# Two attention and recurrence blocks on one core: the first weights and the first norm reordered, and six edits further on

## The chip, the cores and the metric

The kernel runs on one core of a Trainium2 chip. The metric is the device time of one launch, in microseconds (us), lower is better. The core has TensorE (PE, matmuls; PEld is its weight load), VectorE (DVE), ScalarE (ACT), GpSimd (POOL) and SyncE (SP), each working through its own instructions in order and waiting on semaphores.

## The reference, cut to what matters

One sequence of 512 tokens of width 1024 goes through two blocks in float32. The lines that the change touches are these:

```
mod = c @ w_ada + b_ada;  shift, scale, gate = split(mod, 3)
h = x * rsqrt(mean(x*x) + eps) * g_pre * (1 + scale) + shift
proj = h @ w_in                        # queries, keys, values, gates
kc, vc = compress_blocks(k, v)         # overlapping windows + position, a small MLP
...                                    # three attentions, gated
y = (sigmoid(m_a) * (o_a @ w_o_nsa) + sigmoid(m_b) * (o_b @ w_o_swa)) @ w_out
x = x + gate * rms_norm(y, g_post)
# second block: a gated short convolution, an mLSTM, a final rms_norm of the whole
```

## The kernel before

**Layout.** Activations lie with the features on the 128 partitions and the tokens along the free side: `res`, `xhi`, `xlo` are 8 tiles (k = 0 to 7) of 128 x 512. Each float32 product is made of three matmuls, high by high, low by high, high by low, where the high part is the value rounded to `fp32r` and the low part is the rest. So every weight chunk (128 x 2048, 1 MB) that lands in `raw[h]` is split: ACT writes `whi` in two halves (`chunk_lands_and_splits`, line 404), POOL subtracts and writes `wlo` in four pieces (`low_parts`, line 331, `s_lo`). Two chunks are in flight; SP asks for the next chunk once all four low pieces of the one before in that buffer are done.

**The beginning.** SP asks for x, then for the eight rows `ada_w[k]` of the scale and shift weights, with chunk 0 ahead of row 1 and chunk 1 ahead of row 4. ACT squares x, VectorE adds the squares, PE sums over the features (line 454), ACT takes the root (`norm_root_act`, 468), VectorE the reciprocal (475), PE spreads it over the partitions into `aux[2]` (483). Then ACT splits chunk 0, copies the spread into `rstd`, and POOL multiplies each x tile by it (`x_hat`, 361). VectorE makes scale and shift of row k (`shift_and_scale`, two multiply-accumulates over 1024 columns each, line 1375, then 1377 and 1378). ACT applies both to a tile twice, once in float32 and once rounded (1037, 1038), and the low part is taken by VectorE for k < 3 (`low`, 1383) and by POOL for the others (`x_low`, 366). A tile k is ready for PE at `s_xlo` k + 1.

**First projections.** `first_projects` is a list by hand of (chunk, k): chunk 0 for k = 0 to 3, then a mixture. Each entry is six matmuls of 512 columns. Chunk 0 gives the raw compressed keys and values, chunk 1 the first keys. Then come the gate columns, `compress(2, ...)`, `project(3)`, `compress(4, ...)`, `project(5)` and so on.

**Compression input.** Once chunk 0's first half is projected, VectorE adds the position terms (`compression_input`, 1434, eight instructions), ACT rounds (1056), VectorE fills a border (1440) and subtracts (1442); `compress` waits for that. ACT splits chunk 3 ahead of the rounding. `copy_out` takes keys out of PSUM: ACT first (`keys_high_parts`, 1051), VectorE then (1404); `project(5)` may not write its PSUM tile until `copy_out(3)` has emptied it.

**Middle.** The output projections (`wo_tile`, then `w_out_tile`) write PSUM tiles that VectorE or ACT empties; a new tile waits until its bank was emptied. VectorE meanwhile sums the gate weights over partitions (`lane_sums`), PE totals them (line 831), then comes the norm of y (`n1`), and a loop over k: `stt` (1645) and `tt` (1647) make the new residual, ACT rounds it (1173), VectorE takes the low part (`low_u`, 1640), and PE starts the convolution's projections on tile k.

**End.** The last norm (`n4`) is spread twice, to `aux[3]` for ACT's copy that POOL uses, and to `aux[2]` for VectorE.

## Time and profile before

| what | value |
|---|---|
| median of 3 runs | 1523.7 us (1522.71 to 1528.69) |
| the profiled execution, its own time | 1522.71 us |
| its span, first to last instruction | 1521.0 us |
| PE, PEld busy | 97%, 87% |
| DVE, POOL, ACT busy | 48%, 39%, 35% |
| chain that ended last | PE 89%, DVE 5%, issue 2%, POOL 2%, ACT 1% |
| mean granted clock of PE | 0.995 |

The own time is 1.7 us above the span and 1.0 us under the median. Busy time is a share of the span; an engine is counted busy while its instructions execute, so a PE that is 97% busy can still be running slower matmuls in some stretch.

### The profile page before, as it was taken

The numbers are of one execution on the slowest core, as the hardware profiler recorded it, in microseconds if no ns is written. First come the engines' busy times: TensorE is split into PE (matmuls) and PEld (weight loads), VectorE is DVE, ScalarE is ACT, GpSimd is POOL, SyncE is SP. The second block draws the span as 40 slices with busy tenths as digits, with TensorE's granted clock in tenths as the row PEclk, the third lists the DMA queues.
The fourth block names the chain that finished last, engine by engine and source line by source line (L and its number), as shares of the span: only waits on it lengthen the run. The fifth ranks groups of instructions, "written<-read, shape, count | busy, mean of one in ns | idle before, by whom it ended". The sixth has DMA issues, their size and how long they took to land.

```text
span 1521.0 us, 24675 instructions
## 1 busy us (share of the span) xinstructions
PE 1481.1 (97%) x9414; PEld 1330.0 (87%) x9414; DVE 733.2 (48%) x1550; ACT 529.5 (35%) x947; POOL 600.1 (39%) x488
## 2 busy tenths in 40 slices
PE   5999999999999899999999999999999999999997
PEld 3778888888877899999999999998888889889886
DVE  6646666667667743324324221343623533352364
ACT  5544434443424432232232223333323322332333
POOL 5763132321354253353443444434333343433331
PEclk9999999999999999999999999999999999999998
DMA  9341111111344122322322222232222132212211
GB/s 375 112 138 56 56 57 53 61 49 56 111 154 151 56 88 83 107 83 83 110 83 83 90 92 95 83 98 66 83 88 90 62 110 83 89 63 83 84 56 56
DMA packets 23509, 139.76 MB, mean 92 GB/s; under 512 B 3353, under 2 KB 3353, under 8 KB 7586
## 3 DMA queue, kind: packets, MB, share of 16 engines
q1 hardware_dynamic: 18624, 128.46, 23.8%
q10 hardware_dynamic: 4834, 10.60, 2.1%
q8 instruction: 35, 0.57, 0.2%
q14 instruction: 16, 0.13, 0.0%
HBM read 136.93 MB, written 2.11 MB: 91 GB/s over the span
## 4 chain that ended last, share of the span: by engine, by line
PE 89%; DVE 5%; issue 2%; POOL 2%; ACT 1%; DMA 0%; DVEq 0%; POOLq 0%; ACTq 0%
PE lin L416 74%; PE aux L969 3%; PE aux L770 2%; PE aux L715 1%; PE aux L941 1%; PE aux L416 1%; POOL w_lo L331 1%; PE aux L773 1%; PE lin L715 1%; PE aux L747 1%; PE aux L483 1%; DMA residual<-x_t 0%; PE aux L950 0%; POOL x_lo L366 0%; PE aux L454 0%
## 5 line engine op out<-in xcount | busy, mean ns | idle before, releaser
L331 POOL TENSOR_TENSOR w_lo<-w_raw,w_hi 128x512 fp32r<-128x512 f32 x448 | 577.9, 1321 | 894.6 <-ACT w_hi L404 894.6
L416 PE MATMUL lin<-x_hi,w_hi 128*128 128x512 f32 (+2 forms) x2056 | 555.4, 324 | 12.0 <-DVE x_lo L1383 5.3
L416 PE MATMUL lin<-x_lo,w_hi 128*128 128x512 f32 (+2 forms) x2056 | 549.2, 322 | 0.0
L416 PE MATMUL lin<-x_hi,w_lo 128*128 128x512 f32 (+2 forms) x2056 | 548.9, 321 | 0.0
L416 PEld LDWEIGHTS lin<-x_hi,w_hi 128*128 128x128 f32 x2056 | 340.4, 189 | 44.3 <-issue 7.4
L416 PEld LDWEIGHTS lin<-x_hi,w_lo 128*128 128x128 f32 x2056 | 340.1, 189 | 29.7
L416 PEld LDWEIGHTS lin<-x_lo,w_hi 128*128 128x128 f32 x2056 | 339.3, 188 | 27.0 <-issue 1.0
L404 ACT ACTIVATE w_hi<-w_raw 128x1024 fp32r<-128x1024 f32 x224 | 223.9, 1049 | 116.3 <-PE lin L416 112.3
L1090 ACT ACTIVATE prob<-prob,neg_max 128x31 f32<-128x31 f32 (+6 forms) x128 | 60.2, 471 | 131.1 <-DVE neg_max L1520 131.1
L1665 DVE TENSOR_TENSOR conv_in<-conv_c_gate,lin 128x272 f32<-128x272 f32 (+1 forms) x30 | 11.6, 427 | 187.9 <-PE lin L416 187.9
L416 PE MATMUL lin<-mix,w_hi 128*128 128x512 f32 x256 | 80.6, 396 | 0.2 <-DVE mix L1865 0.2
L1191 ACT ACTIVATE squares<-conv_tanh 128x528 f32<-128x528 f32 x16 | 10.3, 645 | 159.1 <-DVE conv_tanh L1683 159.1
L416 PEld LDWEIGHTS lin<-mix,w_hi 128*128 128x128 f32 x256 | 48.0, 188 | 12.2 <-issue 0.6
L416 PE MATMUL lin<-conv_lo,w_hi 128*128 128x272 f32 (+1 forms) x256 | 52.1, 285 | 0.0
L416 PE MATMUL lin<-conv_hi,w_lo 128*128 128x272 f32 (+1 forms) x256 | 52.1, 285 | 0.0
L416 PE MATMUL lin<-conv_hi,w_hi 128*128 128x272 f32 (+1 forms) x256 | 52.1, 285 | 0.0
L416 PE MATMUL lin<-mix,w_lo 128*128 128x512 f32 x128 | 50.6, 395 | 0.0
L1907 DVE TENSOR_TENSOR residual<-residual,lin 128x512 f32<-128x512 f32 x32 | 22.0, 686 | 56.7 <-PE lin L416 56.6
L1801 DVE TENSOR_TENSOR qk_T<-u_rstd,lin 128x512 f32<-128x512 f32 x16 | 11.0, 688 | 67.0 <-PE lin L416 67.0
L1520 DVE TENSOR_REDUCE neg_max<-prob 128x1 f32<-128x31 f32 (+6 forms) x128 | 40.5, 378 | 1.1
L770 PE MATMUL aux<-values,prob_T 128*128 128x64 f32 x320 | 41.0, 275 | 0.0
L1799 DVE TENSOR_TENSOR v_T<-u_rstd,lin 128x272 f32<-128x272 f32 (+1 forms) x32 | 12.3, 426 | 59.2 <-PE lin L416 59.2
(346 smaller groups left out, 1878.7 us busy)
## 6 DMA issues: line engine op xcount, KB each, us to landing
w_raw<-wstream SPq DMA_DIRECT2D x112, 1024.0 KB, 4.7
ada_shift_scale<-w_ada SPq DMA_DIRECT2D x8, 1024.0 KB, 20.3
ada_gate<-w_ada_gate ACTq DMA_DIRECT2D x4, 1024.0 KB, 5.7
residual<-x_t ACTq DMA_DIRECT2D x1, 2048.0 KB, 9.1
out_t<-residual ACTq DMA_DIRECT2D x6, 256.0 KB, 2.9
residual<-x_t SPq DMA_DIRECT2D x1, 1280.0 KB, 7.4
neg_m<-row_store ACTq DMA_DIRECT2D x4, 256.0 KB, 3.2
e_m<-row_store ACTq DMA_DIRECT2D x4, 256.0 KB, 3.2
```

Of the source, the lines that this page charges most:

```text
L331: eng.tensor_tensor(wlo[h][:, cols], raw[h][:, cols], whi[h][:, cols].bitcast(F32), ALU.subtract).then_inc(s_lo, 1)
L404: a.activation(whi[h][:, cols], raw[h][:, cols], ACT.Copy).then_inc(s_hi, 1)
L416: ins = t.matmul(o, w[half][:, c0:c0 + P], x(k, t0, cnt), start=(n == 0), stop=(n == 3 * kts - 1))
L483: ins = t.matmul(aux[bank + b][:, o:o + ln], rcol[0:ln, j:j + 1].to_broadcast([ln, P]), ident[0:ln, 0:ln], start=True, stop=True)
L715: ins = eng.matmul(out, q_parts[:, x, e, qs], part, start=(part is high), stop=(part is low))
L747: eng.transpose(b[0][:, P * j:P * j + P], prob[:, P * j:P * j + P], ident[:])
L770: eng.matmul(o[:, DH * (x + 1):DH * (x + 2)], prob_T[:, 512 * x + P * j:512 * x + P * j + P], v_of(tile, j, e), start=(j == 0), stop=(j == i))
L773: ins = eng.matmul(o[:, 3 * DH:4 * DH], prob_T[:, 1152 + P * j:1152 + P * j + P], v_of(V_B, i - 1 + j, e), start=(j == js[0]), stop=(j == 1))
L969: ins = eng.matmul(h_bank(x)[:, t0:T1], v_part[0:ln, j, fs], a_part[0:ln, j, t0:T1], start=(j == 0 and p == 0), stop=(j == NST - 1 and p = ...
L1090: ins = act(probs[e][:, p0:p1], probs[e][:, p0:p1], ACT.Exp, bias=nmaxs[:, e, x:x + 1], accum_out=prob_ss[:, e, x:x + 1])
L1520: ins = eng.tensor_reduce(nmaxs[:, e, x:x + 1], prob[:, p0:p1], AX.X, ALU.max, negate=True)
L1907: tt(res[:, j, META:T2], res[:, j, META:T2], out_bank(j), ALU.add).then_inc(s_mlo_out, 1)
```

## The change

It has these parts.

1. SP asks for chunk 0 ahead of row 0 and for chunk 1 ahead of row 2.
2. ACT splits chunk 0 ahead of the root; POOL makes all four low pieces of chunk 0 ahead of `x_hat`.
3. VectorE multiplies tile 0 by the spread itself, out of `aux[2]`; ACT copies the spread into `rstd` only behind its work on tile 0, and splits chunk 1 there (it was behind tile 2). POOL makes `x_hat` for k = 1 to 7, in another order among its other pieces. ACT's float32 copy of a tile uses `aux[3 - k % 2]`, as `aux[2]` is still read.
4. `first_projects` goes by k, chunk 0 and chunk 1 in turn.
5. Compression input: ACT rounds ahead of splitting chunk 3; VectorE's border fill no longer waits for the rounding.
6. Output projections use two pairs of banks in turn (`wo_bank`), and the next stage four (`out_bank`).
7. Gate totals are made in two halves around the norm of y, and the norm's squares are totalled without the last addition.
8. `low_u(k - 1)` goes between `stt` and `tt` of tile k.
9. The last norm is spread once; VectorE waits for ACT's copy of it.

```diff
@@ sync
-                if k in (1, 4):
-                    h = k // 4
+                if k in (0, 2):
+                    h = k // 2
                     eng.dma_start(raw[h][:], wstream[h, :, :]).then_inc(raw_full[h], 16)
                 eng.dma_start(ada_w[:, k, :], w_ada[k, :, :]).then_inc(s_ada[k], 16)
@@ gpsimd
-            low_parts(0, 0, pieces=[0])
+            low_parts(0, 0)
             eng.wait_ge(s_rstd, 1)
-            for k in range(3):
-                x_hat(k)
-            low_parts(0, 0, pieces=[1])
+            x_hat(1)
+            low_parts(1, 1, pieces=[0])
+            x_hat(2)
+            low_parts(1, 1, pieces=[1])
             x_hat(3)
-            low_parts(0, 0, pieces=[2])
             x_hat(4)
-            low_parts(0, 0, pieces=[3])
+            low_parts(1, 1, pieces=[2])
+            x_low(3)
             x_hat(5)
-            x_low(3)
-            low_parts(1, 1, pieces=[0])
+            x_low(4)
+            low_parts(1, 1, pieces=[3])
             x_hat(6)
-            x_low(4)
-            low_parts(1, 1, pieces=[1])
+            x_low(5)
             x_hat(7)
-            x_low(5)
-            low_parts(1, 1, pieces=[2])
             x_low(6)
-            low_parts(1, 1, pieces=[3])
             x_low(7)
@@ banks
         def wo_bank(k, x):
-            return aux[x] if k == 1 else lin[x][:, 0, :]
+            return aux[x] if k % 2 else lin[x][:, 0, :]
@@ tensor
-                for c, k in ([(0, k) for k in range(4)] + [(1, 0), (0, 4), (1, 1), (1, 2), (0, 5), (1, 3), (1, 4), (0, 6), (1, 5)]
-                             + [(0, 7), (1, 6), (1, 7)]):
+                for k, c in itertools.product(range(KD), range(2)):
...
-                        if c > 1 or m:
-                            eng.wait_ge(s_wo_out, j - 1)
-                        else:
-                            eng.wait_ge(s_wo_out, x + 1)
+                        eng.wait_ge(s_wo_out, j - 3)
...
-                return group(eng, (j // 2) % 2, (j % 2) * P, 256, KD, lin_outs(j % 2, TB1),
+                return group(eng, (j // 2) % 2, (j % 2) * P, 256, KD, [(out_bank(j), TB1[0])],
...
-                eng.wait_ge(s_out_out, j - 1)
+                if j >= 4:
+                    eng.wait_ge(s_out_out, j - 3)
...
-            for c in range(N_GATE):
+            def gate_total(c):
                 eng.wait_ge(s_gate_sum, c + 1)
                 for j in range(2):
-                    ins = eng.matmul(aux[0][:, 2 * c + j:2 * c + j + 1], gate_acc[:, c, P * j:P * j + P], ones[:, 0:1],
+                    ins = eng.matmul(aux[c // 2][:, 2 * c + j:2 * c + j + 1], gate_acc[:, c, P * j:P * j + P], ones[:, 0:1],
                                      start=True, stop=True)
-            ins.then_inc(s_gate_tot, 1)
-            norm_total_pe(eng, n1, TB1, KD)
+                return ins
+            eng.wait_ge(n1.added, KD - 2)
+            total_columns(eng, ssum, TB1, lambda j: aux[2], last=False)
+            gate_total(0)
+            eng.wait_ge(n1.squared, KD)
+            total_columns(eng, sq[:, (KD - 1) % 2, :], TB1, lambda j: aux[2], first=False).then_inc(n1.total, 1)
+            gate_total(1).then_inc(s_gate_tot, 1)
             norm_spread_pe(eng, n1, TB1)
+            gate_total(2)
+            gate_total(3).then_inc(s_gate_tot, 1)
...
-            norm_spread_pe(eng, n4, TB1, bank=3)
             norm_spread_pe(eng, n4, TB1)
@@ scalar
+            chunk_lands_and_splits(eng, 0)
             norm_root_act(eng, n0, TB1, D)
-            chunk_lands_and_splits(eng, 0)
-            eng.wait_ge(n0.spread, 1)
-            act(rstd[:, 0:T1], aux[2][:], ACT.Copy).then_inc(s_rstd, 1)
-            eng.dma_start(res[:, :, 0:META], meta_t).then_inc(s_x, 16)
-            eng.wait_ge(s_rstd, 1)
...
-                if k == 2:
+                if k == 0:
+                    act(rstd[:, 0:T1], aux[2][:], ACT.Copy).then_inc(s_rstd, 1)
+                    eng.dma_start(res[:, :, 0:META], meta_t).then_inc(s_x, 16)
                     chunk_lands_and_splits(eng, START["proj"] + 1)
...
             chunk_lands_and_splits(eng, START["proj"] + 2)
+            compression_input_high(0)
             chunk_lands_and_splits(eng, START["proj"] + 3)
-            compression_input_high(0)
...
-            act(rstd[:, 0:T1], aux[3][:], ACT.Copy).then_inc(s_rstd, 1)
+            act(rstd[:, 0:T1], aux[2][:], ACT.Copy).then_inc(s_rstd, 1)
@@ vector
             shift_and_scale(0, lambda: norm_invert_dve(eng, n0, TB1))
-            for k in range(1, KD):
+            eng.wait_ge(n0.spread, 1)
+            tt(res[:, 0, META:T2], res[:, 0, META:T2], aux[2][:], ALU.mult).then_inc(s_xhat, 1)
+            shift_and_scale(1, lambda: low(0))
+            for k in range(2, KD):
                 shift_and_scale(k)
                 if k <= LOW_DVE:
                     low(k - 1)
...
-                eng.wait_ge(s_cin_hi, src + 1)
+                eng.wait_ge(s_cin, src + 1)
                 own.up(ts(cin_parts[src][:, :, 0, 2 * NC:64], cin[:, :, 0, 0:64 - 2 * NC], 0.0, None, ALU.mult))
                 own.settle()
+                eng.wait_ge(s_cin_hi, src + 1)
...
             norm_invert_dve(eng, n1, TB1)
+            post_gate(0)
...
+                if k == KD // 2:
+                    post_gate(1)
                 own.up(stt(aux[3][:], m_a[:, k, :], gpost[:, k:k + 1], aux[2][:], ALU.mult, ALU.mult))
+                if k:
+                    low_u(k - 1)
                 own.settle()
                 tt(res[:, k, META:T2], res[:, k, META:T2], aux[3][:], ALU.add).then_inc(s_x1, 1)
-                if k:
-                    low_u(k - 1)
...
-            eng.wait_ge(n4.spread, 2)
+            eng.wait_ge(n4.spread, 1)
+            eng.wait_ge(s_rstd, 2)
```

`post_gate(half)` waits for that half of the gate totals, adds the bias to four columns and multiplies four columns of `g_post`: two short VectorE instructions, each followed by a wait for its own end.

## Rows read from the trace of the kernel before

**Rows 1.** The page, part 1: busy us, share of the span, instructions.

```profile
PE 1481.1 (97%) x9414; PEld 1330.0 (87%) x9414; DVE 733.2 (48%) x1550; ACT 529.5 (35%) x947; POOL 600.1 (39%) x488
```

**Rows 2.** Timeline, PE, beginning: start us, us, instruction, count [idle before it, releaser].

```profile
23.96 0.77 PE L416 MATMUL lin<-x_hi,w_hi 128*128 128x512 f32 x1 [4.45 <-DVE x_lo L1383]
24.53 0.63 PE L416 MATMUL lin<-x_lo,w_hi 128*128 128x512 f32 x1
24.95 0.63 PE L416 MATMUL lin<-x_hi,w_lo 128*128 128x512 f32 x1
...
58.04 0.38 PE L636 MATMUL aux<-w_hi,cmp_in_hi_lo 128*126 128x256 f32 x1 [2.14 <-DVE cmp_in_hi_lo L1442]
```

**Rows 3.** The chain that ended last, beginning: start us, us, what.

```profile
73.93 11.39 PE lin L416 x48
```

**Rows 4.** Timeline, VectorE, beginning.

```profile
23.13 0.69 DVE L1383 TENSOR_TENSOR x_lo<-aux,x_hi 128x512 fp32r<-128x512 f32 x1 [1.50 <-ACT x_hi L1038]
...
41.00 0.26 DVE L1378 TENSOR_SCALAR scale_c<-mod,small_inputs 128x1 f32<-128x1 f32 x1
...
55.79 2.20 DVE L1442 TENSOR_TENSOR cmp_in_hi_lo<-cmp_in,cmp_in_hi_lo 128x992 fp32r<-128x992 f32 x1
58.02 2.80 DVE L1404 TENSOR_TENSOR keys_lo_twice<-aux,keys_hi_twice 64x512 fp32r<-64x512 f32 x4
...
62.89 3.05 DVE L1434 TENSOR_TENSOR cmp_in<-lin,small_inputs 64x248 f32<-64x248 f32 x8
```

**Rows 5.** Timeline, ScalarE, beginning.

```profile
16.90 0.27 ACT L468 ACTIVATE rstd_columns<-aux,eps 128x4 f32<-128x4 f32 x1 [4.45 <-PE aux L454]
17.06 1.99 ACT L404 ACTIVATE w_hi<-w_raw 128x1024 fp32r<-128x1024 f32 x2
19.55 0.60 ACT L1027 ACTIVATE rstd<-aux 128x512 f32<-128x512 f32 x1 [0.49 <-PE aux L483]
...
21.58 0.78 ACT L1037 ACTIVATE aux<-residual,mod,scale_c 128x512 f32<-128x512 f32 x1 [1.43 <-POOL residual L361]
...
54.23 1.02 ACT L1056 ACTIVATE cmp_in_hi_lo<-cmp_in 128x992 fp32r<-128x992 f32 x1
55.16 2.38 ACT L1051 ACTIVATE keys_hi_twice<-aux 64x512 fp32r<-64x512 f32 x4
```

**Rows 6.** Timeline, GpSimd, beginning.

```profile
44.03 1.31 POOL L366 TENSOR_TENSOR x_lo<-tmp,x_hi 128x512 fp32r<-128x512 f32 x1
```

**Rows 7.** DMA issues of 2 to 2.6 us: count, KB, us to landing.

```profile
ada_shift_scale<-w_ada SPq DMA_DIRECT2D x1, 1024.0 KB, 10.7
w_raw<-wstream SPq DMA_DIRECT2D x1, 1024.0 KB, 12.7
```

**Rows 8.** Timeline, SP, beginning.

```profile
1.91 0.48 SPq L312 DMA_DIRECT2D ada_shift_scale<-w_ada  x1
2.43 0.64 SPq L311 DMA_DIRECT2D w_raw<-wstream  x1
```

**Rows 9.** Timeline, PE, middle.

```profile
455.83 0.50 PE L416 MATMUL lin<-y_hi,w_hi 128*128 128x512 f32 x1 [0.47 <-ACT merge_a L1167]
...
497.93 0.81 PE L416 MATMUL lin<-x_hi,w_hi 128*128 128x272 f32 x2 [3.93 <-DVE x_lo L1640]
```

**Rows 10.** Timeline, ScalarE and VectorE, middle.

```profile
490.83 1.28 ACT L468 ACT_TABLE_LOAD   x1
...
496.94 0.93 DVE L1640 SCALAR_TENSOR_TENSOR x_lo<-residual,small_inputs,x_hi 128x528 fp32r<-128x528 f32 x1
...
503.31 0.76 DVE L1640 SCALAR_TENSOR_TENSOR x_lo<-residual,small_inputs,x_hi 128x528 fp32r<-128x528 f32 x1
```

**Rows 11.** Timeline, all engines, end.

```profile
1510.47 3.04 PE L483 MATMUL aux<-ident,rstd_columns 128*128 128x128 f32 x16 [0.74 <-DVE rstd_columns L475]
...
1512.51 2.48 POOL L394 TENSOR_TENSOR residual<-residual,rstd 128x512 f32<-128x512 f32 x2 [18.52 <-ACT rstd L1321]
1513.55 4.04 DVE L1919 SCALAR_TENSOR_TENSOR residual<-residual,small_inputs,aux 128x512 f32<-128x512 f32 x6 [3.14 <-PE aux L483]
```

25 lines of the change are left out of this document (15 added, 10 removed).

## The prediction, made before the changed kernel was run

> **What bounds the kernel now.** The page comes first: PE is busy 97% of the span [rows 1], so only two things can shorten the kernel, PE idle before its next matmul and PE running slowly. Then I read PE's own timeline for idle time, stretch by stretch, and for each gap the timelines of the engines named as releasers. Three stretches have gaps that this change touches.
>
> The beginning: the first projection matmul starts at 23.96, when VectorE's first low part is out, and `compress(2)` at 58.04, after 2.14 us of idle for the compression input [rows 2]. The next fixed point is `project(5)`, which starts at 73.93 and runs 48 matmuls in 11.39 us, 0.237 each [rows 3]. From there to the attention stage PE waits for nothing that the change moves, so what counts is how much earlier that 73.93 comes. The reader is to see in VectorE's rows how its scale rows set the pace [rows 4], in ACT's that it idles 4.45 us before the root and that the rounding of the compression input comes late, at 54.23 [rows 5], in POOL's that it is still at tile 7 at 44.03 [rows 6], and in the issues when each megabyte lands [rows 7, 8]. The middle has small PE gaps for emptied banks and one of 3.93 us at the second norm [rows 9, 10]. The end is a serial tail [rows 11].
>
> **Beginning, step by step.** Row 0 and chunk 0 land at 1.91 + 10.7 = 12.6 and 2.43 + 12.7 = 15.1, so 2.5 us for a megabyte [rows 7, 8]. One queue carries them in the order asked, so they swap: chunk 0 at 12.6, row 0 at 15.1, row 1 still at 17.6, chunk 1 at 20.1, rows 2 and 3 2.5 us later than before (22.6, 25.1), rows 4 to 7 as before.
>
> ACT is idle from 12.45 to 16.90 [rows 5]. The split of chunk 0 takes 1.99, so 12.7 to 14.7, hidden; if chunk 0 came after 14.9, the root would wait for it, microsecond for microsecond. POOL's four pieces at 1.3 each [rows 6] fall from 13.8 to 19.0, where it idled. Row 0 costs VectorE nothing while its first multiply-accumulate ends before the root at 17.17: from scale step to scale step VectorE needs (41.26 - 23.82 - 2 x 0.6) / 6 = 2.71 us [rows 4], two such instructions among it, so the first ends by 15.1 + 1.35 = 16.5; 0.7 us of cover.
>
> The spread is out at 19.5, when ACT began its copy (0.60), and ACT's work on tile 0 began at 21.58 after waiting for POOL [rows 5]. Now VectorE's product takes 0.69 (as `low`, also with one operand in PSUM [rows 4]): 19.55 to 20.25. ACT's tile 0 is 20.3 to 21.85, `low(0)` ends at 22.55 instead of 23.82, PE starts at 22.7: 1.26 earlier. ACT then pays what was moved here: copy 0.6 to 22.4, chunk 1 in 2.0 to 24.35. The meta tokens' transfer goes 2.8 us later with the copy and isn't needed before the second norm. POOL starts `x_hat(1)` at 22.4.
>
> VectorE, after `low(0)`, makes the second half of step 1 to 24.1; step 2 to 26.75, `low(1)` to 27.45, step 3, `low(2)` to 30.75, then steps 4 to 7 with scales at 33.4, 36.1, 38.85, 41.55, 0.3 later than before. POOL, at 1.25 to 1.3 an operation: `x_low(3)` ends 33.1, `x_low(4)` 36.4 (it waits for ACT's tile 4, 33.5 to 35.05), then a piece of chunk 1, `x_hat(6)`, `x_low(5)` to 40.2, `x_low(6)` 42.75, `x_low(7)` 44.55. Six matmuls take 1.39, a tile with both chunks 2.77. PE is held by `x_low(5)` until 40.35, then works through: tile 7's chunk 0 is 45.9 to 47.3, chunk 1 ends at 48.65. The chunk pieces of the new order are all out earlier. The early ask for chunk 2 (at 19 instead of 30) stands behind the rows in the queue, lands near 38 as before, and is needed at 47.5.
>
> Compression input: VectorE's eight instructions, 3.05 [rows 4], run 46.8 to 49.9; ACT rounds at once (1.02) to 50.95, where it used to split chunk 3 first; border hidden; subtraction 2.20 to 53.2. `compress(2)` starts at 53.25 against 58.04 [rows 2]: 4.8 earlier. From here keys bind: chunk 3's split to 52.95, first keys on ACT 2.38 to 55.35, VectorE starts its keys there instead of 58.02; as before 62.89 - 58.02 = 4.87 later the second compression input starts, at 60.2, ends 63.3; rounding 1.02, next keys 2.4 on ACT to 66.8, 2.80 on VectorE to 69.65 [rows 4, 5]. `project(5)` writes over the PSUM tile that these keys leave, so it starts at 69.7 instead of 73.93. **Beginning: -4.2** (bounds -2.6, if only the start of the keys counts and more is lost behind it; -4.8, if the keys don't bind).
>
> **Middle.** At 455.83 PE idles 0.47 for an emptied bank, and its first matmul takes 0.50 against a pace of 0.237: 0.73 in all [rows 9]. A second gap alike, of 0.55, stands in the projections before. Edit 6 removes both waits, and PE-bound work follows each: -1.5 (bounds -1.0, idle alone, and -1.6). Edit 7: ACT's table load of 1.28 at 490.83 starts when ACT's last copy is done and ends at 492.11 [rows 10]; it holds the root however early PE has the total, so beyond the shift I take -0.15 (0 to -0.5). The half totals behind the spread fall in PE's 3.93 of idle. Edit 8 brings the first low part ahead of one `tt`, some 0.7 earlier, but each later round carries the same work, and `post_gate(1)` adds 0.4 inside it; at tile 7 VectorE and PE are about level. I take 0 (bounds -0.7, +0.6). **Middle: -1.6** (-2.8 to -0.4).
>
> A rule speaks against edit 8. The low part that runs under POOL's split took 0.93, a later one 0.76 [rows 10]. The Trainium skill (SBUF — State Buffer, Who interferes with whom) says that a VectorE operation with two SBUF inputs and a GpSimd operation that reads SBUF exclude each other, the second waiting for the whole of the first; the two rows agree in sign. By it the first two low parts, moved ahead, could each wait for half a POOL piece, an estimate of 0.65 us each, and the middle would be -0.3 and the whole near 1517.3, which falls in the case "less" below; by the rows it is 0.2 each, inside the bounds.
>
> **End.** Two spreads take 3.04; POOL, which follows ACT's 0.60 copy of the first, starts at 12.51 us past 1500, VectorE after the second at 13.55 [rows 11]. With one spread both start at 12.5. **End: -1.05** (-0.8 to -1.1). VectorE's six products then set the last transfers as before; POOL's two and their transfers end earlier than these.
>
> **Sum.** -4.2 - 1.6 - 1.05 = -6.85: 1522.71 gives 1515.9. That own time lies 1.0 under the median of 1523.7, which would give 1516.9; I take 1516.3, between them. 0.5% of the median, what a measurement here can tell from no change, is 7.6 us: the forecast lies just inside.
>
> **Rivals.**
> - *More, past 0.5%.* The keys don't bind `project(5)` and edit 8 is worth its 0.7: -4.8 - 2.3 - 1.05 = -8.15, near 1514.9. For it: the 4.8 at `compress(2)` is itself on the path. Against: both keys blocks wait for ACT in rows that the change only shifts.
> - *Less: the pace of tiles.* POOL or VectorE slip by 1.5 us among more work of each other, or keys start late: -2.6 - 1.1 - 1.05 = -4.7, near 1518.3. For it: `x_low(5)` has no slack.
> - *Hidden anyway.* Only the tail is gained, because PE's gaps reopen at the next chunk: -1 to -2, near 1521.5. Against: PE is continuous behind 73.93.
> - *Slower: PE stays at half clock.* The first matmuls start 0.42 apart at 24.53 and 24.95, after 4.45 us idle [rows 2], against 0.237 later: the levels of 1.2 and 2.4 GHz. The new order leaves several gaps of up to 1 us in the first projections. If all 96 matmuls ran at 0.427 they would end at 22.7 + 41 = 63.7, tile 7's chunk 0 at 61.1, 13.8 later than above; with 4.2 and 2.65 gained: +7, near 1529.6. It costs the whole gain once 54 of the 96 are slow (22.7 + 96 x 0.237 + 54 x 0.19 = 55.7, 7 past the 48.65), so until about 46 us. Against: in the trace the clock rose among gaps of 0.3 and 0.5.
>
> The Trainium skill (TensorE: Matmul & The Clock Gate, HAM oscillation) warns that idle gaps between bursts can send the array back to half rate; the traced beginning shows slow matmuls only behind the long gap, so by the trace this rule does not decide.
>
> **Chances and range.** Forecast 0.47, more 0.27, less 0.18, hidden 0.04, slower 0.04. A share of the forecast's own spread (bounds about 1.3 either way) reaches past 7.6, a share of "more" doesn't: faster by over 0.5% 0.33, within 0.62, slower 0.05. Range 1513.3 to 1519.3: it takes in "more" and "less".
>
> **What would show it.** The first projection matmul near 22.7; PE's wait at tile 5; ACT's rounding near 50 and chunk 3 behind it; `compress(2)` near 53.3; `project(5)` near 69.7, released by VectorE's keys and not by POOL; no PE gaps for banks; the root right behind the table load; one spread at the end and VectorE's first product 1.05 earlier against the end of the last matmul. Wrong, if chunk 0 lands after 14.9, if row 0's product ends after 17.2, if matmuls stay 0.42 apart past 35 us, or if `project(5)` waits for a chunk's split instead.

## The result, and the profile after

The changed kernel takes 1520.89 us (median of 22 runs, 1517.60 to 1524.78), the kernel before, beside it, 1527.38 us (22 runs, 1522.71 to 1531.52). The ratio is 0.9964, 95% interval 0.9956 to 0.9972: 4.3 to 6.7 us faster, best estimate 5.5, inside the 0.5% that the prediction called no measurable change. The two medians lie 6.5 us apart. The predicted gain was 6.85 us; the predicted time, 1516.3 with 1513.3 to 1519.3, missed. Most of that miss is the level of the kernel before: 1523.7 in the three runs shown, which hold the two lowest of the 22, and 1527.4 over all.

The profiled execution after took 1518.73 us, its span is 1517.0 us. The busy row answers to [rows 1]:

```profile
PE 1483.0 (98%) x9414; PEld 1333.2 (88%) x9414; DVE 733.6 (48%) x1552; ACT 529.7 (35%) x947; POOL 599.8 (40%) x487
```

As both kernels run the same matmuls in nearly the same order, the n-th of one can be set against the n-th of the other. That gives the gain as it builds up (us against before):

| place | shift |
|---|---|
| first projection matmul | -1.36 |
| `project(5)` | -3.98 |
| before the output projections | -3.94 |
| behind them (edit 6) | -5.50 |
| root of the norm of y (ScalarE) | -5.68 |
| convolution in full flow ("the flow": PE's row that waits for `conv_b`, at 538.00 before) | -4.91 |
| behind the mLSTM's norm | -3.32 |
| VectorE's first product of the end | -4.47 |
| end of the span | -4.0 |

So there are two places where a gain was handed back: 0.8 us between the norm of y and the convolution, 1.6 us at the mLSTM's norm.

**The beginning.** PE's timeline after, beginning; it answers to [rows 2, 3]:

```profile
22.60 0.77 PE L415 MATMUL lin<-x_hi,w_hi 128*128 128x512 f32 x1 [3.15 <-DVE x_lo L1384]
...
40.12 0.50 PE L415 MATMUL lin<-x_hi,w_hi 128*128 128x512 f32 x1 [0.70 <-POOL x_lo L368]
...
52.27 0.33 PE L634 MATMUL aux<-w_hi,cmp_in_hi_lo 128*126 128x256 f32 x1
...
55.92 0.47 PE L415 MATMUL lin<-x_hi,w_hi 128*128 128x512 f32 x1 [0.59 <-POOL w_lo L333]
...
69.95 0.47 PE L415 MATMUL lin<-x_hi,w_hi 128*128 128x512 f32 x1 [0.32 <-POOL w_lo L333]
```

The first three are `first_projects` at tiles 0 and 5 and `compress(2)`, which now waits for nothing at its start; then `project(3)` and `project(5)`, both released by a low piece of POOL. ACT, VectorE and POOL in the same stretch ([rows 4 to 6]):

```profile
12.59 2.00 ACT L403 ACTIVATE w_hi<-w_raw 128x1024 fp32r<-128x1024 f32 x2 [0.20 <-DMA w_raw<-wstream]
...
49.76 1.05 ACT L1057 ACTIVATE cmp_in_hi_lo<-cmp_in 128x992 fp32r<-128x992 f32 x1 [0.33 <-DVE cmp_in L1438]
...
67.38 2.01 ACT L403 ACTIVATE w_hi<-w_raw 128x1024 fp32r<-128x1024 f32 x2 [0.86 <-PE lin L415]
```

```profile
50.91 1.25 DVE L1447 TENSOR_TENSOR cmp_in_hi_lo<-cmp_in,cmp_in_hi_lo 128x992 fp32r<-128x992 f32 x1 [0.96 <-ACT cmp_in_hi_lo L1057]
...
66.62 2.80 DVE L1408 TENSOR_TENSOR keys_lo_twice<-lin,keys_hi_twice 64x512 fp32r<-64x512 f32 x4
```

```profile
48.56 10.97 POOL L333 TENSOR_TENSOR w_lo<-w_raw,w_hi 128x512 fp32r<-128x512 f32 x8 [4.12 <-ACT w_hi L403]
...
68.52 6.58 POOL L333 TENSOR_TENSOR w_lo<-w_raw,w_hi 128x512 fp32r<-128x512 f32 x5 [0.81 <-ACT w_hi L403]
```

VectorE's keys are out at 66.62 + 2.80 = 69.42, half a microsecond before `project(5)` starts. It starts behind POOL's first piece of chunk 5 (from 68.52), that behind ACT's first half of it (from 67.38), and ACT had waited 0.86 us for PE to finish `project(3)`.

**The middle.** PE's two gaps for emptied banks are gone: between 395 and 486 us PE has no row with an idle time. At the norm of y, ACT, PE, VectorE and POOL ([rows 9, 10]):

```profile
485.33 1.28 ACT L467 ACT_TABLE_LOAD   x1
486.62 0.27 ACT L467 ACTIVATE rstd_columns<-aux,eps 128x4 f32<-128x4 f32 x1
```

```profile
487.16 1.73 PE L482 MATMUL aux<-ident,rstd_columns 128*128 128x128 f32 x8 [0.40 <-DVE rstd_columns L474]
...
492.25 0.81 PE L415 MATMUL lin<-x_hi,w_hi 128*128 128x272 f32 x2 [1.86 <-DVE x_lo L1653]
```

```profile
488.98 0.76 DVE L1660 SCALAR_TENSOR_TENSOR aux<-merge_a,small_inputs,aux 128x512 f32<-128x512 f32 x1 [1.64 <-PE aux L482]
...
491.26 0.93 DVE L1653 SCALAR_TENSOR_TENSOR x_lo<-residual,small_inputs,x_hi 128x528 fp32r<-128x528 f32 x1
...
497.16 0.16 DVE L1641 TENSOR_TENSOR mod<-aux,small_inputs 128x4 f32<-128x4 f32 x1
...
498.22 0.76 DVE L1653 SCALAR_TENSOR_TENSOR x_lo<-residual,small_inputs,x_hi 128x528 fp32r<-128x528 f32 x1
```

```profile
487.91 5.43 POOL L333 TENSOR_TENSOR w_lo<-w_raw,w_hi 128x512 fp32r<-128x512 f32 x4 [7.17 <-ACT w_hi L403]
```

The root stands right behind the table load, as predicted. The low part of tile 3 (498.22) is the fourth of VectorE's loop, behind the second half of the gate (497.16).

PE's last wait ahead of the flow comes later, at the norm of the convolution. VectorE after, and PE's row that needs its sum of squares:

```profile
506.90 0.77 DVE L1653 SCALAR_TENSOR_TENSOR x_lo<-residual,small_inputs,x_hi 128x528 fp32r<-128x528 f32 x1 [0.81 <-ACT x_hi L1174]
...
508.37 6.50 DVE L1671 TENSOR_TENSOR square_sum<-square_sum,merge_a 128x512 f32<-128x512 f32 x6
514.97 0.38 DVE L1674 TENSOR_REDUCE square_sum<-squares 128x16 f32<-128x128 f32 x1
...
515.49 1.17 PE L453 MATMUL lin<-ones,square_sum 128*16 128x1 f32 x10
```

VectorE in the profile before:

```profile
509.51 1.66 DVE L1640 SCALAR_TENSOR_TENSOR x_lo<-residual,small_inputs,x_hi 128x528 fp32r<-128x528 f32 x2
...
511.88 4.68 DVE L1656 TENSOR_TENSOR square_sum<-square_sum,merge_a 128x512 f32<-128x512 f32 x6
516.65 0.39 DVE L1659 TENSOR_REDUCE square_sum<-squares 128x16 f32<-128x128 f32 x1
```

Before, the last two low parts stand side by side. After, the last one stands a round apart, waits 0.81 us for ACT's rounding and ends 21.05 behind the root instead of 18.87. The six additions then run beside POOL's split of the next chunk (from 511.34) and take 6.50 instead of 4.68. PE's row starts 0.14 behind the end of VectorE's sum; before, it came 3.4 behind it.

**The mLSTM's norm.** The spread of this norm took 1.48 us in the profile before; after:

```profile
971.91 2.39 PE L482 MATMUL aux<-ident,rstd_columns 16*128 16x16 f32 x10 [0.73 <-DVE rstd_columns L474]
```

The windows view (busy us of each engine, then PE's granted clock) for 970 to 980 us says why: 0.83 after, where it was 1.00 before. PE spent 3.41 us at half clock, 1.2 GHz, behind the idle at this norm, and was 1.6 us later for it.

```profile
970.00:980.00 10.00, 9.27 (x44) 7.99 (x44) 6.17 (x16) 2.29 (x4) 5.01 (x4) 0.83 0.10 25
```

**The end** ([rows 11]):

```profile
1507.15 1.19 PE L482 MATMUL aux<-ident,rstd_columns 128*128 128x128 f32 x8 [0.74 <-DVE rstd_columns L474]
...
1509.04 2.49 POOL L393 TENSOR_TENSOR residual<-residual,rstd 128x512 f32<-128x512 f32 x2 [18.37 <-ACT rstd L1322]
1509.08 4.04 DVE L1935 SCALAR_TENSOR_TENSOR residual<-residual,small_inputs,aux 128x512 f32<-128x512 f32 x6 [1.99 <-ACT rstd L1322]
1509.86 4.42 ACTq L1325 DMA_DIRECT2D out_t<-residual  x6
```

Against the shift of -3.32 that stood before it, the first product gains 1.15. ACT's six transfer issues then take 4.42 us, where the profile before has 3.88, and 0.65 is left at the end of the span (3.97 against 3.32).

### The profile page after: what moved, and what is told of

The parts are those of the page before. It is cut to its first block, busy times and chain, and to the rows that moved or that the text cites. A ratio compares the mean times of both kernels' runs of the same rounds, so it can differ in the third digit from the quotient of the medians.

```text
span 1517.0 us, 24678 instructions
## 1 busy us (share of the span) xinstructions
PE 1483.0 (98%) x9414; PEld 1333.2 (88%) x9414; DVE 733.6 (48%) x1552; ACT 529.7 (35%) x947; POOL 599.8 (40%) x487
## 4 chain that ended last, share of the span: by engine, by line
PE 90%; DVE 5%; POOL 1%; issue 1%; ACT 1%; DMA 0%; DVEq 0%; POOLq 0%; ACTq 0%
PE lin L415 74%; PE aux L973 3%; PE aux L768 2%; PE aux L415 2%; PE aux L713 1%; PE aux L945 1%; POOL w_lo L333 1%; PE aux L771 1%; PE lin L713 1%; DVE ada_shift_scale L1376 1%; PE aux L745 1%; PE aux L482 1%; DMA residual<-x_t 0%; PE aux L954 0%; PE aux L765 0%
## 5 line engine op out<-in xcount | busy, mean ns | idle before, releaser
L415 PE MATMUL lin<-x_hi,w_hi 128*128 128x272 f32 (+1 forms) x2032 | 546.3, 324 | 7.3 <-DVE x_lo L1384 3.5
L415 PE MATMUL lin<-x_lo,w_hi 128*128 128x272 f32 (+1 forms) x2032 | 540.1, 321 | 0.0
L415 PE MATMUL lin<-x_hi,w_lo 128*128 128x272 f32 (+1 forms) x2032 | 539.6, 321 | 0.0
L415 PEld LDWEIGHTS lin<-x_hi,w_hi 128*128 128x128 f32 x2032 | 336.3, 189 | 37.1 <-issue 6.1
L415 PEld LDWEIGHTS lin<-x_hi,w_lo 128*128 128x128 f32 x2032 | 335.8, 189 | 28.6
L415 PEld LDWEIGHTS lin<-x_lo,w_hi 128*128 128x128 f32 x2032 | 335.3, 189 | 26.0 <-issue 1.0
```

The lines of the kernel that those rows point to most:

```text
L415: ins = t.matmul(o, w[half][:, c0:c0 + P], x(k, t0, cnt), start=(n == 0), stop=(n == 3 * kts - 1))
```

## The experiments

Each was timed beside the kernel before on the same chip; 0.1% is 1.5 us. Since single executions differ by several microseconds, most verdicts rest on places in the trace.

### What sets `project(5)`: begin_only, order5_only, keys_first, chunk0_first

**begin_only** is the kernel before with edits 1 to 4 of the diff ahead of the prediction; the compression input keeps its old order.

```diff
-                if k in (1, 4):
-                    h = k // 4
+                if k in (0, 2):
+                    h = k // 2
...
             chunk_lands_and_splits(eng, START["proj"] + 2)
             chunk_lands_and_splits(eng, START["proj"] + 3)
             compression_input_high(0)
```

> The kernel before with edits 1 to 4 alone (weights ahead of the scale rows, chunk 0 split before the root, VectorE's own first tile, projections by k); the compression input keeps its old order. In the trace of the whole change project(5) starts 3.98 us earlier than before, released by the split of chunk 5 and not by VectorE's keys. Theory A (the pace of the weight splits sets project(5)): the late compression input stalls compress(2) by about 2.3 us, to near 54.5, but the splits go on meanwhile; project(5) is early by 3.0 to 4.0 us and this kernel is 3.0 to 4.0 faster. Theory B (the prediction: keys bind, and the compression input must be early for them): most of the gain needs edit 5; project(5) is early by only 1.3 to 2.4 us. Output projections, middle and end as before.

Measured: 1524.59 against 1526.71, ratio 0.9981 (0.9966 to 0.9996). `project(5)` at 70.73, 3.20 early, as the first theory said; the time gained is 0.6 to 5.2 us by the interval.

**order5_only** is edit 5 alone.

```diff
             chunk_lands_and_splits(eng, START["proj"] + 2)
+            compression_input_high(0)
             chunk_lands_and_splits(eng, START["proj"] + 3)
-            compression_input_high(0)
...
```

> The kernel before with edit 5 alone: ACT rounds the compression input ahead of splitting chunk 3, and the border fill does not wait for the rounding. Before, PE idled 2.14 us ahead of compress(2) at 58.04. Theory A (splits set the pace): compress(2) starts up to 2.1 us earlier, but the split of chunk 3 is 1 us later, so project(5) gains between -0.5 and 1.0 us. Theory B (keys and the compression input set the pace): project(5) gains 1.5 to 2.1 us. The whole moves by the same amount.

Measured: 1525.10 against 1526.71, 0.9986 (0.9972 to 1.0000). `project(5)` at 72.21, 1.72 early: what the second theory said, against the first.

**keys_first** is the whole change with the first keys ahead of chunk 3 on ACT.

```diff
-            chunk_lands_and_splits(eng, START["proj"] + 3)
             keys_high_parts(1)
+            chunk_lands_and_splits(eng, START["proj"] + 3)
```

> The whole change, with the first keys rounded ahead of the split of chunk 3 on ACT. Theory B (keys bind project(5), as predicted): keys are out about 2 us earlier and project(5) starts 1.5 to 2 us earlier than the 69.95 of the whole change. Theory A (the splits of the weights set it): chunk 3's first half comes 2.4 us later, project(3) waits for it, and project(5) is 0.5 to 2.4 us later.

Measured: 1520.77 against 1527.26, 0.9959 (0.9947 to 0.9971). The second keys are out 1.5 us earlier, at 67.92, and `project(5)` does not move (70.13; this trace lies 0.1 to 0.2 later throughout):

```profile
65.12 2.80 DVE L1408 TENSOR_TENSOR keys_lo_twice<-lin,keys_hi_twice 64x512 fp32r<-64x512 f32 x4 [0.74 <-ACT keys_hi_twice L1052]
```

```profile
70.13 0.47 PE L415 MATMUL lin<-x_hi,w_hi 128*128 128x512 f32 x1 [0.32 <-POOL w_lo L333]
```

So keys do not bind. Nor did the split of chunk 3 hold `project(3)` back.

**chunk0_first** is the whole change with another end of `first_projects`.

```diff
-                for k, c in itertools.product(range(KD), range(2)):
+                for k, c in list(itertools.product(range(KD - 2), range(2))) + [(6, 0), (7, 0), (6, 1), (7, 1)]:
```

> The whole change, with both of chunk 0's entries of tiles 6 and 7 ahead of chunk 1's at the end of the first projections. The matmuls are the same, but chunk 0's total is done one entry (6 matmuls, 1.39 us) earlier. Where the compression input and the keys bind, project(5) comes up to 1.4 us earlier; where POOL's split of chunks 2 and 5 binds, the gain is 0 to 0.3, since POOL's work is not moved. From the trace of the whole change (project(5) released by POOL's low part) I expect 0 to 0.4.

Measured: 1519.55 against 1527.26, 0.9957 (0.9942 to 0.9971). `project(5)` at 69.05, 1.1 earlier than in the whole change, which I had not expected: ACT may split chunk 2 only when PE is done with chunk 0, so POOL's work did move (its eight pieces start at 47.63 instead of 48.56).

The four together settle what neither theory had. From the start of `project(3)` to that of `project(5)` it is 13.96 us before (59.97 to 73.93), 14.03 in the whole change, 13.95, 14.04, 14.04 and 14.03 in these runs: 48 matmuls of `project(3)`, then ACT's first half of chunk 5, then POOL's first piece of it. What the beginning is worth is decided at the start of `project(3)`. That waits for the later of two things: `compress(2)`, held by the compression input (before, begin_only), or the fifth of POOL's pieces behind the end of chunk 0 (the others). In the whole change one of these five, the third, took 2.25 us (51.06 to 53.31) beside VectorE's subtraction, where its neighbours took 1.3.

### The middle: banks_only, gate_lowu, no_lowu, no_gate_lowu, pool_yields

**banks_only** is edit 6 alone.

```diff
-            return aux[x] if k == 1 else lin[x][:, 0, :]
+            return aux[x] if k % 2 else lin[x][:, 0, :]
...
```

> The kernel before with edit 6 alone: the output projections alternate two pairs of banks and the next stage four. Theory: the two gaps of 0.47 and 0.55 us with their slow first matmuls go, and PE-bound work follows, so the norm of y starts 1.5 us earlier and the whole is 1.5 us faster. Rival: the time is given back at the norm (PE waits there for ACT's table load), so that the convolution's first matmul is only 0.5 to 1.0 us earlier.

Measured: 1526.44 against 1526.71, 1.0000 (0.9990 to 1.0011). The projections end 1.57 earlier than their beginning was (+0.29 to -1.28), and at the convolution's flow all is gone (-0.06). The rival was too mild. Its profile met the late step of the table below, 1.23 later at the first low part, and 10.24 us of half clock at the norm where the profile before has 6.83. order5_only, with the longer half clock but not the late step, already starts its flow 0.9 later behind the root.

**gate_lowu** is edits 7 and 8 alone.

```diff
...
+                if k == KD // 2:
+                    post_gate(1)
                 own.up(stt(aux[3][:], m_a[:, k, :], gpost[:, k:k + 1], aux[2][:], ALU.mult, ALU.mult))
+                if k:
+                    low_u(k - 1)
                 own.settle()
                 tt(res[:, k, META:T2], res[:, k, META:T2], aux[3][:], ALU.add).then_inc(s_x1, 1)
-                if k:
-                    low_u(k - 1)
```

> The kernel before with edits 7 and 8 alone: gate totals in halves around the norm of y, its squares totalled without the last addition, and the low part ahead of the last addition of a tile. In the trace of the whole change this stretch gave 0.6 us back, with PE at half its clock for 10.24 us instead of 6.83. Theory A (the edits cost nothing in themselves; the loss is the length of the half clock, which differs from execution to execution): with 6.83 us of half clock the convolution's second tile starts 0 to 0.7 earlier than before, with 10.24 us it is 0.5 to 1.0 later. Theory B (edit 7 or 8 itself costs, in the two instructions in the loop or in low parts slowed by POOL): 0.4 to 0.7 later whatever the clock does.

Measured: 1527.14 against 1527.26, 1.0001 (0.9986 to 1.0017). Against the kernel before, the root is 1.5 later and the flow 3.5, so 2.0 are lost between them, with 10.24 us of half clock: beyond both theories. VectorE's first low part took 1.82 us:

```profile
498.78 1.82 DVE L1656 SCALAR_TENSOR_TENSOR x_lo<-residual,small_inputs,x_hi 128x528 fp32r<-128x528 f32 x1
...
500.52 0.67 DVE L1667 TENSOR_TENSOR residual<-residual,aux 128x512 f32<-128x512 f32 x1
```

That row led to a table over these traces, counted from the start of the root: when VectorE asks for the first low part, when that ends, when the low part of tile 3 ends.

| kernel | asked | first ends | tile 3 ends |
|---|---|---|---|
| before | 4.64 | 5.57 | 11.77 |
| order5_only, tail_only | 4.65, 4.64 | 5.57, 5.58 | 11.77, 11.78 |
| banks_only | 5.56 | 6.81 | 13.00 |
| begin_only | 4.91 | 6.80 | 13.01 |
| whole change | 4.64 | 5.57 | 12.36 |
| keys_first | 4.07 | 5.58 | 12.37 |
| chunk0_first | 4.98 | 6.80 | 13.59 |
| gate_lowu | 4.99 | 6.81 | 13.60 |

Whenever it is asked, between 4.07 and 5.56, the first low part ends at one of two times, 1.23 apart. Call them the early and the late step. POOL starts its four pieces 1.29 after the root (487.91 in the whole change), at about 1.24 each: the third ends at 5.01, the fourth at 6.23 unless it is held up, and the low part ends 0.56 behind one or the other. Where the low part comes early, the four pieces take 5.43 us together (the whole change, keys_first); where it comes late, 4.94 or 4.95 (after_again, gate_lowu).

**no_lowu** is the whole change without edit 8.

```diff
-                if k:
-                    low_u(k - 1)
                 own.settle()
                 tt(res[:, k, META:T2], res[:, k, META:T2], aux[3][:], ALU.add).then_inc(s_x1, 1)
+                if k:
+                    low_u(k - 1)
```

> The whole change without edit 8 (the low part goes behind the last addition again). Theory A (edit 8 moves only the first tiles; the stretch is paced by VectorE's round of 2.1 to 2.2 us a tile): the convolution's first matmul comes up to 0.7 later than in the whole change, counted from the root, but the low part of tile 3, which releases PE for good, ends within 0.3 of it, and the round takes 2.07 instead of 2.17. Theory B (edit 8 is worth its 0.7, or costs by meeting POOL's split): tile 3's low part 0.7 later, or 0.5 and more earlier, after what its first low part took beyond 0.76 is taken off. The first low part itself (0.93 to 1.9 in the runs so far) depends on where in POOL's piece it falls, in either order.

Measured: 1518.27 against 1526.20, 0.9948 (0.9930 to 0.9966). It met the late step (6.80); tile 3 ends at 13.40, where edit 8 has 13.59 and the old order 13.00. So at tile 3 the gate's second half costs 0.40 and edit 8 another 0.19, as the first theory said. Further on edit 8 does more: without it VectorE's six additions take 4.67, and its sum of squares ends 3.4 us ahead of PE's need.

**no_gate_lowu** is the whole change without edits 7 and 8 (the lines of gate_lowu turned round, gate totals in one).

```diff
...
-            gate_total(1).then_inc(s_gate_tot, 1)
...
+            norm_total_pe(eng, n1, TB1, KD)
             norm_spread_pe(eng, n1, TB1)
-            gate_total(2)
-            gate_total(3).then_inc(s_gate_tot, 1)
...
```

> The whole change without edits 7 and 8. Theory A (the two give nothing at the first low part, which ends with GpSimd's piece, and then cost 0.40 for the second half of the gate and some 0.1 a tile): the root comes 0.15 to 0.2 later against the end of the projections, but tile 3's low part ends 11.77 or 13.00 after the root (two steps) instead of 12.36 or 13.59, so the convolution's steady stretch is 0.4 earlier at an equal step, if PE's half clock does not hold it. Theory B (edits 7 and 8 are neutral): as in the whole change, 12.4 or 13.6.

Measured: 1517.87 against 1524.16, 0.9961 (0.9948 to 0.9975), the late step again, and tile 3 at 12.99.

This prices the two edits at the flow. Counted from the root, at the late step and with 10.24 us of half clock in each, the flow starts at 46.90 here, at 47.33 in no_lowu and at 47.67 with both (chunk0_first, gate_lowu): 0.43 for edit 7, 0.34 for edit 8. At the early step it is 45.70 before and 46.46 in the whole change and in keys_first, 0.76 later again. The 2.0 of gate_lowu are these 0.77 and the late step. With both edits PE's row at the norm of the convolution starts within 0.15 us of the end of VectorE's sum of squares in every profile but busy_n3's; without edit 8 it comes 3 us or more behind it.

**pool_yields** keeps POOL out of VectorE's way.

```diff
+            low_parts(1, 1, meets, 2, pieces=[0, 1])
+            eng.wait_ge(s_ulo, 1)
+            low_parts(1, 1, meets, 2, pieces=[2])
+            eng.wait_ge(s_ulo, 2)
+            low_parts(1, 1, meets, 2, pieces=[3])
```

> The whole change; GpSimd makes the third low piece of the convolution's second chunk only after VectorE's first low part, and the fourth after its second. In fourteen runs the first low part ended either 5.57 to 5.61 or 6.80 to 6.82 us after the start of the root, whatever VectorE had done before; the step of 1.23 is one piece of GpSimd. Theory A (VectorE's low part waits for the end of the piece that GpSimd has in work): the first low part takes 0.76 to 0.8 and ends 4.8 to 5.5 after the root, with no step; tile 3's low part ends 11.5 to 12.1 after the root, where it was 12.36 or 13.59. Theory B (ACT's rounding or the clock sets it): the first low part still ends at 5.57 or 6.80.

Measured: 1519.81 against 1524.16, 0.9967 (0.9954 to 0.9980). VectorE and POOL at the norm of y:

```profile
490.96 0.77 DVE L1663 SCALAR_TENSOR_TENSOR x_lo<-residual,small_inputs,x_hi 128x528 fp32r<-128x528 f32 x1
```

```profile
488.12 2.50 POOL L333 TENSOR_TENSOR w_lo<-w_raw,w_hi 128x512 fp32r<-128x512 f32 x2 [7.17 <-ACT w_hi L413]
491.81 1.28 POOL L333 TENSOR_TENSOR w_lo<-w_raw,w_hi 128x512 fp32r<-128x512 f32 x1 [1.19 <-DVE x_lo L1663]
```

The first low part takes 0.77 and ends 4.89 after the root, on neither step; tile 3 ends at 11.68 and the flow starts 0.5 earlier than in the whole change. The first theory stands. In time this half microsecond doesn't show.

### The clock: busy_n1, busy_n3, lag1_busy, all_four

**busy_n1** fills PE's idle time at the norm of y.

```diff
+            def keep_busy(n):
+                for _ in range(n):
+                    eng.matmul(lin[0][:, 0, :], yhi[:, 0, 0:P], yhi[:, 0, :], start=True, stop=True)
...
+            keep_busy(2)
             eng.wait_ge(n1.squared, KD)
...
+            keep_busy(8)
```

> The whole change, with eleven extra matmuls around the norm of y, which write a bank that nobody reads: two ahead of the total of the squares, one ahead of the spread, eight behind the gate totals. Theory (the half clock behind the norm follows PE's idling): the clock stays up or comes back earlier, the spread takes 1.16 or less instead of 1.73, and the convolution's second tile comes 0.6 to 2 us earlier than in the whole change. Rival: the clock falls all the same, and the extra matmuls at 0.43 each hold the first real one back, so that it loses up to 0.5.

Measured: 1520.54 against 1527.26, 0.9964 (0.9951 to 0.9977). The clock did stay up (1.00 in the first window, 0.61 in the whole change):

```profile
490.00:500.00 10.00, 7.17 (x47) 5.93 (x46) 9.75 (x15) 5.03 (x8) 3.80 (x3) 1.00 0.29 107
```

and nothing came of it, because PE now waits for VectorE: for its low parts, the last of them tile 3, and then for the sum of squares (515.94).

```profile
494.88 0.51 PE L415 MATMUL lin<-x_hi,w_hi 128*128 128x272 f32 x2 [0.43 <-DVE x_lo L1661]
...
497.04 0.51 PE L415 MATMUL lin<-x_hi,w_hi 128*128 128x272 f32 x2 [0.45 <-DVE x_lo L1661]
...
499.50 0.52 PE L415 MATMUL lin<-x_hi,w_hi 128*128 128x272 f32 x2 [0.72 <-DVE x_lo L1661]
```

The flow starts 46.50 behind the root, as in the whole change (46.46): the half clock was not what handed the gain back.

**busy_n3** does the same at the mLSTM's norm.

```diff
+            for _ in range(6):
+                eng.matmul(lin[0][:, 0, :], xhi[:, 0, 0:P], xhi[:, 0, 0:T1], start=True, stop=True)
             norm_spread_pe(eng, n3, TB2)
```

> The whole change, with six extra matmuls between the total and the spread of the mLSTM's norm, which write a bank that nobody reads then. In the profiled execution of the whole change PE ran 3.41 us at half clock there and lost 1.6 us; before, it did not. Theory (the half clock follows PE's idling at this norm and comes in a part of the executions only): with the extra matmuls the clock stays at full speed there in the profiled execution, and the median over runs is 0.3 to 1.2 us lower than that of the whole change. Rival: the half clock comes anyway, or the extra matmuls hold the spread back: 0 to 0.5 us higher.

Measured: 1520.95 against 1526.20, 0.9960 (0.9948 to 0.9971), no better. No half clock there in its profile, but after_again had none either, without fillers; inconclusive.

**lag1_busy** is busy_n1 with PE's third convolution projection one tile behind.

```diff
-            LAG = 3
+            LAG = 1
```

> The eleven extra matmuls around the norm of y, and PE takes the third projection of the convolution one tile behind the first two instead of three (the second half of the gate goes to tile 1 for that). In the run with extra matmuls alone the clock stayed at full speed, but PE then waited for VectorE's low parts at tiles 1 to 3, some 2.0 us with the slower first matmuls, so nothing was gained. Theory (that stretch is bound by VectorE's round of 2.17 us and the 1.47 us of matmuls between): with more matmuls between two low parts the waits shrink to 0.3 to 1.0 us in all, and the convolution's steady stretch starts 1.0 to 1.6 us earlier than in that run. Rival: the weights of the third projection are not split early enough, or aux banks hold it back; no gain.

Measured: 1523.43 against 1526.20, 0.9975 (0.9962 to 0.9988): no gain, and by its median worse, though the interval overlaps that of the whole change. In its trace the clock fell at the norm all the same. Further on PE came to the norm of the convolution before VectorE had added the squares, waited, and ran a further 3.41 us at half clock; the flow lost 3.0 us there:

```profile
517.36 1.44 PE L453 MATMUL lin<-ones,square_sum 128*16 128x1 f32 x10 [1.49 <-DVE square_sum L1682]
```

**all_four** adds chunk0_first and busy_n3 to it (the edits shown).

```diff
+                for k, c in list(itertools.product(range(KD - 2), range(2))) + [(6, 0), (7, 0), (6, 1), (7, 1)]:
...
+            LAG = 1
```

> The whole change with chunk 0's entries first (1.1 to 1.4 at project(5)), the extra matmuls at both norms, and the third projection of the convolution one tile behind: by the parts 2.5 to 3.5 us earlier at the convolution's steady stretch than the whole change, and up to 1.6 more at the mLSTM's norm where that one had half clock: a median of 1516.5 to 1518.5 where the whole change has 1520.9, ratio 0.993 to 0.9945. Rival: parts of it are given back at the norms, as the 1.1 of the run with chunk 0 first was: 1519 to 1520.5.

Measured: 1521.41 against 1526.20, 0.9963 (0.9950 to 0.9977). The same wait (1.50 at 517.27) stands in its profile, with the half clock behind it, another near 109 us and the slower pace told of at the end.

### The end: tail_only

Edit 9 alone.

```diff
-            norm_spread_pe(eng, n4, TB1, bank=3)
             norm_spread_pe(eng, n4, TB1)
```

> The kernel before with edit 9 alone: the last norm is spread once. The prediction's term: 1.05 us off the end. Rival, from the trace of the whole change: VectorE's first product comes 1.15 earlier behind the last matmul, but the last transfers' issues take 0.5 us longer, so that only 0.6 to 0.7 us is left at the end of the span. Nothing moves ahead of the last norm.

Measured: 1525.87 against 1526.71, 0.9995 (0.9982 to 1.0008). From the last total to the end of the span it gains 0.7 (shift +3.88 there, +3.2 at the end), as the rival said, with 4.42 us for the six issues. The shift itself comes from a half clock near 59 us and the slower pace told of at the end, far from this edit.

```profile
1516.26 4.04 DVE L1919 SCALAR_TENSOR_TENSOR residual<-residual,small_inputs,aux 128x512 f32<-128x512 f32 x6 [1.96 <-ACT rstd L1320]
1517.04 4.42 ACTq L1323 DMA_DIRECT2D out_t<-residual  x6
```

The 0.7 is not the edit's own worth. In the profile before, PE fell to half clock at 1511.32, inside its two spreads, which took 3.04. begin_only and gate_lowu also spread twice, but at full clock until the spreads were done; begin_only:

```profile
1512.63 2.05 PE L482 MATMUL aux<-ident,rstd_columns 128*128 128x128 f32 x16 [0.74 <-DVE rstd_columns L474]
```

From the start of the spread to the end of the span it is 10.51 us before, 10.02 and 10.04 in these two, and 9.83 in tail_only, with one spread at full clock: there the edit is worth 0.2. The six issues take 4.41 us in begin_only and gate_lowu as well, without the edit. In both, VectorE's first product starts 0.22 behind POOL's; in the profile before it starts 1.04 behind, and the issues take 3.88.

### Two repairs together, and the change once more: chunk0_yields, after_again

**chunk0_yields** is the whole change with chunk0_first's order and GpSimd's yield.

```diff
+                for k, c in list(itertools.product(range(KD - 2), range(2))) + [(6, 0), (7, 0), (6, 1), (7, 1)]:
...
+            eng.wait_ge(s_ulo, 1)
+            low_parts(1, 1, meets, 2, pieces=[2])
```

> The whole change with chunk 0's entries first and with GpSimd yielding to the first two low parts. By the parts: project(5) 1.1 earlier than in the whole change, and the first low part 0.75 earlier than its early step: the convolution's steady stretch 1.1 to 1.9 earlier, and 2.3 to 3.1 earlier than where the late step was hit. Median 1518.5 to 1519.5 where the whole change has 1520.9. Rival: PE's half clock holds the stretch instead, and only 0.5 or less is left of it.

Measured: 1517.80 against 1524.16, 0.9953 (0.9936 to 0.9969), beside 1519.45 for the whole change in the same rounds. The medians favour it by 1.65 us, but the intervals overlap, so it is not shown to be faster. In its profile the flow starts at -4.68, no better than -4.91, since an extra half clock near 109 us took 1.5; the first low part ends at 5.27, on neither step.

**after_again** is the changed kernel with no line edited.

> The whole change once more, on the same chip as the version above, since its executions differ by up to 7 us. Theory (its time is a sum of a few things that come or do not come in an execution: a half clock of 3.41 us at 1.4 to 1.6 each, the pace of the convolution at 2.3, the step of the first low part at 1.2): a median of 1520 to 1522 again, and before 5 to 7 us above it; its profiled execution shows some of these present and others not. Rival: the level goes with the chip, and both levels move together.

Measured: 1519.45 against 1524.16, 0.9972 (0.9960 to 0.9984). Its median lies 0.5 below what I expected and the distance to before is 4.7, less than the 5 to 7; the kernel before was lower by 3 as well. Whether the level goes with the chip stays open: on this same chip an earlier round gave the kernel before 1526.71. What can differ inside one kernel is seen in the two profiles: the first has the early step (5.57) and the half clock at the mLSTM's norm, the second the late step (6.79) and no half clock there:

```profile
491.85 1.80 DVE L1653 SCALAR_TENSOR_TENSOR x_lo<-residual,small_inputs,x_hi 128x528 fp32r<-128x528 f32 x1
```

```profile
973.36 1.48 PE L482 MATMUL aux<-ident,rstd_columns 16*128 16x16 f32 x10 [0.74 <-DVE rstd_columns L474]
```

## Why the prediction was right or wrong

**The level, the step that failed worst.** "I take 1516.3, between them" set the sum of 6.85 against 1522.71 and a median of three. Of the 22 runs of the kernel before, 1522.71 is the lowest; their median is 4.7 above it. Three executions were too few to know the level, and these were low by chance. In that profile the mLSTM's norm is at full clock, the first low part meets the early step and the convolution runs at its quicker pace (below): it was an execution with almost nothing gone wrong (the half clock at its end aside). 6.85 below the later median is 1520.5, 0.4 from the measured 1520.89; that the gain looks so well met is in part luck, as the next paragraphs show.

**The beginning: size right, releaser wrong.** First matmul 22.60 (22.7 forecast), the wait at tile 5 at 40.12 (40.35), ACT's rounding at 49.76 (49.9): right, and so was the cover, chunk 0 landing before 12.6. The subtraction took 1.25 where 2.20 was taken, so `compress(2)` came at 52.27 instead of 53.25, which brought nothing, as it then waits for POOL's pieces. "From here keys bind" is the step that failed: keys_first took 1.5 us off the keys and `project(5)` stayed; it waits for a chunk's split, which the prediction itself had named as a sign of being wrong. That -4.2 was nearly met (-3.98) is chance: both chains ended within 0.6 us of each other. The row was there to read before, under `project(5)` in PE's own timeline, where the chain of waits showed only its duration:

```profile
73.93 0.47 PE L416 MATMUL lin<-x_hi,w_hi 128*128 128x512 f32 x1 [0.32 <-POOL w_lo L331]
```

**The middle: -1.6 forecast, -0.9 got.** Edit 6 gave 1.56 (1.5 forecast), the root came 0.18 earlier on its own (0.15 forecast). The term that failed is "Edit 8 ... I take 0", which also held the second half of the gate. At tile 3 the two cost 0.59 (12.36 against 11.77): 0.40 for the gate, 0.19 for the order, at the upper bound of 0.6. At the flow they cost 0.77. "At tile 7 VectorE and PE are about level" failed too: the two put the last low part 2.2 us later, the six additions behind it meet POOL's split, and PE's last wait is for their sum. The 0.7 that should pay for it at the first low part is not there, since that waits for the end of POOL's third piece whether asked at 4.07 or 4.64. The Trainium skill (SBUF — State Buffer, Who interferes with whom) has the rule: a VectorE operation with two SBUF inputs and a GpSimd operation that reads SBUF exclude each other, and the later one waits for the whole of the other. I weighed it as an estimate of 0.65 a tile against rows of 0.93 and 0.76 and went by the rows. The measurements agree with the rule: 0.77 with POOL kept away, up to 1.89 with it, and a step of 1.23, one piece of POOL.

**The end: -1.05 forecast, -0.65 got.** The product itself came 1.15 earlier, but "Two spreads take 3.04" priced the second spread from a row that ran partly at half clock. At full clock two take 2.05 and one 1.16, and the whole edit gives 0.2. "VectorE's six products then set the last transfers as before" failed: the issues took 0.5 longer, the last two 0.89 and 0.85 each where they took 0.56 and 0.58. tail_only shows the same. begin_only and gate_lowu have the slow issues without the edit, so they go with VectorE's and POOL's products running side by side; why the issues are slower then was not tried.

**The sum.** -3.98 at `project(5)`, -0.93 from there to the convolution, -0.65 at the end: -5.6, against the measured 5.5. The agreement is of one pair of profiles with a median, and its last term holds the half clock of one of them. The profiled pair shows only 4.0, as its second execution met the half clock at the mLSTM's norm (1.6), where no instruction was changed.

**The rivals.** "Slower" did not come: full clock from 26.76, earlier than before (29.93). "More" was right that the keys do not bind, but POOL's pieces do, so `project(5)` gained 3.98 and not 4.8; and it failed with edit 8. "Less" gave -4.7 with POOL or VectorE slipping at the tiles; that did not happen, the loss came in the middle and at the end. "Hidden anyway" did not happen. By the base of the forecast itself (1516.3 + 6.85) the times given for the rivals would lie 0.1 to 0.5 higher; nothing hangs on it.

## What to carry to other kernels

Ask for the releaser of the instruction at a fixed point in its engine's own timeline, and test it by moving the rival releaser, before building a sum on it. Where VectorE and GpSimd meet as they do here, an earlier request buys nothing until it crosses the end of a GpSimd piece, and then it buys or loses a whole piece. When an order inside a loop is changed, follow it to the instruction behind the loop's last round. Before a row's duration goes into a sum, look at the granted clock in it. A profile is one execution: before adding a gain to its time, see whether it is a typical one of its kernel.
